# Bias rows made beside the gate, keys chosen in the mixers and in attention, experts with tokens stationary

## The edit

1. The stage `make_bias` is gone. The matmul of the bias table with the one-hot table now gives one row of 2184 values a head (5 matmuls in the gate stage, ahead of its own). The rows go to DRAM once, and DMAs copy each to 128 equal rows (8 for the sample). Attention over the prompt reads the skewed rows itself, head by head, with a semaphore for each pair of heads.
2. The mixers run two bisection steps behind each third unit of the first half (18 instead of 9), 14 in the second half, and then, one block of queries a unit, choose the prompt's keys. The masks are written over the scores, as 0 and -1; the identity that TensorE adds them with holds the large number.
3. The selection for the sample is cut in seven steps, which attention's VectorE program takes behind every second unit from unit 8.
4. The sample's share of the retention state moves from units 6, 7, 9, 10 to units 7, 10, 13, 16.
5. An expert's gate and up products have the tokens as stationary operand and 512 columns of weights as the moving one; the product h is turned by TensorE and copied by ScalarE. The down product of an expert comes behind the turns of the expert after it. Gate and up weights are loaded anew when the gate and up products are done, down weights when the down product is done.

```diff
 # gate
+            sp.dma_start(rb[:, :], S["rel_bias"]).then_inc(b_loaded, 16)
+            sp.dma_start(hot, S["c_onehot"]).then_inc(b_loaded, 16)
+            sp.wait_ge(b_taken, len(parts_b))
+            sp.dma_start(S["bias_rows"], rows).then_inc(b_stored, 16)
+            sp.wait_ge(b_stored, 16)
+            for h in range(H):
+                sp.dma_start(S["skew"][h], S["bias_rows"][h:h + 1, FIRST:FIRST + SEQ + P].to_broadcast([P, SEQ + P])).then_inc(skewed, 16)
+                sp.dma_start(S["skew_s"][h * DS:(h + 1) * DS, :], S["bias_rows"][h:h + 1, :PAST + 2 * DS].to_broadcast([DS, PAST + 2 * DS])
+                             ).then_inc(skewed, 16)
             sp.wait_ge(blank_ready, 1)
...
+            pe.wait_ge(b_loaded, 32)
+            for q, (a, n) in enumerate(parts_b):
+                if q >= 2:
+                    pe.wait_ge(b_taken, q - 1)
+                nc.tensor.matmul(psB[q % 2][:, :n], rb[:, :], hot[:, a:a + n], start=True, stop=True).then_inc(b_ready, 1)
             pe.wait_ge(w_loaded, 16)
...
 # mixers
-    halving_in = {u: n for n, u in enumerate(list(range(2, SECOND, 3)) + list(range(SECOND, SECOND + BISECT - TILES)))}
-    spread_round = {6: 0, 7: 1, 9: 2, 10: 3}
+    halving_in = {3 * p + 2: (2 * p, 2 * p + 1) for p in range(TILES)}
+    halving_in.update({SECOND + n - 2 * TILES: (n,) for n in range(2 * TILES, BISECT)})
+    CHOOSE = SECOND + BISECT - 2 * TILES
+    blocks = list(range(TOPK // P, NT))
...
+            def choose(i):
...
+                link(nc.vector.tensor_scalar(above, s, X["hi"][:, i:i + 1], None, ALU.is_gt, ALU.add, accum_out=found[:, i:i + 1]))
+                link(nc.vector.scalar_tensor_tensor(band, s, X["lo"][:, i:i + 1], above, ALU.is_ge, ALU.subtract))
+                link(nc.vector.tensor_scalar(left[:, i:i + 1], found[:, i:i + 1], -1.0, float(TOPK), ALU.mult, ALU.add))
+                link(nc.vector.tensor_tensor_scan(place, band, band, 0.0, ALU.add, ALU.max))
+                link(nc.vector.scalar_tensor_tensor(band, place, left[:, i:i + 1], band, ALU.is_le, ALU.mult))
+                link(nc.vector.scalar_tensor_tensor(X["mask"](i), band, -1.0, above, ALU.add, ALU.add))
...
-                if u in halving_in:
-                    if halving_in[u]:
-                        move_bounds(dve, halving_in[u] - 1)
-                    count_keys(dve, halving_in[u])
-            move_bounds(dve, BISECT - 1)
+                for it in halving_in.get(u, ()):
+                    if it:
+                        move_bounds(dve, it - 1)
+                    count_keys(dve, it)
+                if u == CHOOSE:
+                    move_bounds(dve, BISECT - 1)
+                if 0 <= u - CHOOSE < len(blocks):
+                    choose(blocks[u - CHOOSE])
...
 # prompt_attention
+        @block.sync
+        def _(sp):
+            sp.wait_ge(skewed, 16 * 2 * H)
+            for h in range(H):
+                src = S["skew"][h].rearrange("p l -> (p l)")
+                src = src[P - 1:P - 1 + P * (SEQ + P - 1)].rearrange("(p l) -> p l", l=SEQ + P - 1)[:, :SEQ]
+                sp.dma_start(T["bias"][:, h, :], src).then_inc(bias_loaded[h // 2], 16)
...
+                if u < PAIRS:
+                    dve.wait_ge(bias_loaded[pr], 32)
...
+                if u >= 8 and u % 2 == 0:
+                    choose_for_sample((u - 8) // 2)
...
 # experts
+                sp.wait_ge(g_ready, e - (RING - 1))
+                load_gate_up(sp, S, E, e, j)
                 sp.wait_ge(y_ready, e - (RING - 1))
-                load_expert(sp, S, E, e, j)
+                load_down(sp, S, E, e, j)
...
-                for m in range(2 * K2):
-                    w = wg if m < K2 else wu
-                    f = m % K2
-                    for k in range(KD):
-                        mm = nc.tensor.matmul(psG[:, b, m * CAP:(m + 1) * CAP], w[:, j, k, f * P:(f + 1) * P], xT[:, b, k, :],
-                                              start=(k == 0), stop=(k == KD - 1), skip_group_check=True)
+                for k in range(KD):
+                    mm = nc.tensor.matmul(psG[:CAP, b, :], xT[:, b, k, :], wgu[:, j, k, :], start=(k == 0), stop=(k == KD - 1))
                 mm.then_inc(g_ready, 1)
                 if not (isinstance(it, int) and e == NE - 1):
                     turn(it, j + 1)
+                if not at_start(it, j, 1):
+                    down(it, j - 1)
                 pe.wait_ge(h_ready, e + 1)
...
+                for f in range(K2):
+                    mm = nc.tensor.transpose(psG[:, b, f * CAP:(f + 1) * CAP], h[:, b, f * P:(f + 1) * P], A["identity"][:CAP, :CAP])
+                mm.then_inc(h_turned, 1)
```

More of the change, by code:

```diff
@@ L46 @@
 N_QI = IH * 64 + 64 + IH
+HOT = PAST + DS + P
 def rows_of(i):
@@ L188, in _, with gate @@
                 pool.wait_ge(xn_stored[1], 16 * (TILES // 2))
-def gate(nc, S, A, w, w_loaded, blank):
+def gate(nc, S, A, w, w_loaded, blank, skewed):
+    FIRST = PAST + DS - SEQ
     parts = [(b, t) for b in range(PAIRS) for t in (0, 4, NT)]
@@ L197, in gate @@
         z_ready, z_taken, blank_ready, cleared = sem("z_ready"), sem("z_taken"), sem("blank_ready"), sem("cleared")
+        rb = ctx.enter_context(nc.sbuf_tensor("gt_rb", [32, H], F32))
+        spare = A["w"][:, 0:2, :, :].rearrange("p c k n -> p (c k n)")
+        hot, rows = spare[:32, :HOT], spare[:H, HOT:2 * HOT]
+        psB = [ctx.enter_context(nc.psum_tensor(f"gt_psB{j}", [H, 512], F32)) for j in range(2)]
+        parts_b = [(a, min(512, HOT - a)) for a in range(0, HOT, 512)]
+        b_loaded, b_ready, b_taken, b_stored = sem("b_loaded"), sem("b_ready"), sem("b_taken"), sem("b_stored")
         block = ctx.enter_context(nc.Block())
@@ L226, in _ @@
         def _(act):
+            for q, (a, n) in enumerate(parts_b):
+                act.wait_ge(b_ready, q + 1)
+                nc.scalar.activation(rows[:, a:a + n], psB[q % 2][:, :n], ACT.Copy).then_inc(b_taken, 1)
             for q, (b, t) in enumerate(parts):
@@ L320, in mixers @@
     for q in range(TILES):
-        turns_in[SECOND + 3 * q + 2].append(("qa", q))
+        turns_in[SECOND + 3 * q + (3 if q < 2 else 2)].append(("qa", q))
         turns_in[SECOND + 3 * q + 3].append(("ka", q))
@@ L366, in mixers @@
         k_stored, v_stored, state_stored = sem("k_stored"), sem("v_stored"), sem("state_stored")
-        act_halve, begin_halving, count_keys, move_bounds = bisection(nc, sb, sem, X)
+        found, left = sb("found", [P, TILES]), sb("left", [P, TILES])
+        act_halve, begin_halving, count_keys, move_bounds, junk = bisection(nc, sb, sem, X)
         block = ctx.enter_context(nc.Block())
@@ L489, in update @@
             def update(q):
-                pe.wait_ge(su_taken, min(2 * q, PAIRS))
+                pe.wait_ge(su_taken, min(q, PAIRS))
                 if q > 1:
@@ L501, in sample_update @@
                     pe.wait_ge(su_taken, pr)
-                if pr == 2:
-                    pe.wait_ge(state_ready, 1)
+                    pe.wait_ge(state_ready, pr)
                 for hh in range(2):
@@ L523, in _ @@
                     update(p - 1)
-                if u in spread_round:
-                    sample_update(spread_round[u])
+                if u in (7, 10, 13, 16):
+                    sample_update((u - 7) // 3)
         @block.scalar
@@ L622, in _ @@
                     nc.scalar.activation(rms[:n, c, :], ssq[:n, c, :], ACT.Sqrt).then_inc(head_rooted[c], 1)
-                if u in halving_in:
-                    act_halve(act, halving_in[u])
+                for it in halving_in.get(u, ()):
+                    act_halve(act, it)
         @block.vector
@@ L742, in scale_heads @@
                 ins.then_inc(normed[c], 1)
+            def choose(i):
+                s = X["sc"](i)
+                n = s.shape[1]
+                above, band, place = junk[:, :n], junk[:, SEQ:SEQ + n], A["va"][:, 6:8, :].rearrange("p i w -> p (i w)")[:, :n]
+                link(nc.vector.tensor_scalar(above, s, X["hi"][:, i:i + 1], None, ALU.is_gt, ALU.add, accum_out=found[:, i:i + 1]))
[4 more added lines that the diff above has]
+                link(nc.vector.scalar_tensor_tensor(X["mask"](i), band, -1.0, above, ALU.add, ALU.add))
             for u in range(UNITS + 1):
@@ L774, in _ @@
                     spread_values(0)
-                if u in (7, 8, 10, 11):
-                    pr = (7, 8, 10, 11).index(u)
+                if u in (8, 11, 14, 17):
+                    pr = (u - 8) // 3
                     move_sample_state(pr)
@@ L1014, in move_bounds @@
         dve.wait_ge(dve_step, base + STEPS)
[L1016 to L1045, removed]
@@ L1048, in make_bias @@
[L1048 to L1124, removed]
-            dve.wait_ge(loaded, 32)
-            nc.vector.tensor_copy(rep[:, :, :], rb[:, :].unsqueeze(2).to_broadcast([32, H, P])).then_inc(spread, 1)
-            nc.vector.tensor_copy(rep_s[:, :, :], rb[:, :].unsqueeze(2).to_broadcast([32, H, DS])).then_inc(spread, 1)
```

(132 more changed lines are left out.)

5 lines of the change are left out of this document (1 added, 4 removed).

## The program it belongs to

```python
# which keys a query attends to
s = einsum("bthd,bsd->bths", qi, kidx) * IDX_DIM ** -0.5
score = einsum("bths,bth->bts", relu(s), wi)
score = where(key_pos <= q_pos, score, -inf)
_, idx = top_k(score, k_top)                       # k_top = 256
# attention over the kept keys
logits = einsum("bthd,btkhd->bthk", q, kg) * HEAD_DIM ** -0.5
logits = logits + swapaxes(rel_bias[_rel_bucket(q_pos - idx)], -1, -2)
p = softmax(where(valid, logits, -1e30))
out = einsum("bthk,btkhd->bthd", p, vg)
# experts: 1024 -> 256 -> 1024
h = silu(einsum("nd,edf->nef", uf, w_gate)) * einsum("nd,edf->nef", uf, w_up)
y = einsum("nef,efd->nd", h * combine[:, :, None], w_down)
```

## Baseline

| what | before |
|---|---|
| median of three runs | 1846.77 us |
| the profiled execution: its own time, its span | 1846.16 us, 1844.3 us |
| TensorE busy in the span | 1558.7 us (85%) |
| VectorE, ScalarE, GpSimd busy | 754.1, 507.8, 169.1 us |
| granted TensorE clock, mean | 0.89 |
| 32 matmuls of 512 columns in a row in the mixers (717.40 us) | 13.90 us |
| experts, 1500 to 1600 us: TensorE busy, DMA share, GB/s | 98.35 us, 0.96, 343 |

### Profiler output for the unedited kernel

The page is one execution under the profiler, slowest core; times in us unless marked ns, Lnnn a source line. Parts: engine busy times, 40 slices in busy tenths (PEclk is TensorE's granted clock), DMA queues, the critical chain, the costliest instruction groups (busy, mean ns, idle before and its releaser), DMA issues. The chain is left out here.

```text
span 1844.3 us, 23259 instructions
## 1 busy us (share of the span) xinstructions
PE 1558.7 (85%) x8837; PEld 944.4 (51%) x8851; DVE 754.1 (41%) x1908; ACT 507.8 (28%) x950; POOL 169.1 (9%) x226
## 2 busy tenths in 40 slices
PE   4998889799999998869968989799709999999950
PEld 3564225355544444336634556455307777777740
DVE  4006333556566884877754545122241111111104
ACT  3015222233356774236632223000100111111100
POOL 0001000000000000000021332000041000000004
PEclk7999578899989999579978999899858999999975
DMA  7404120010120000500039887484107999999728
GB/s 222 159 5 131 57 69 1 0 24 0 59 85 15 23 27 30 189 24 1 1 97 371 360 341 304 137 303 156 63 2 234 343 339 337 339 339 341 267 95 299
DMA packets 152589, 285.38 MB, mean 155 GB/s; under 512 B 36720, under 2 KB 106000, under 8 KB 144144
## 3 DMA queue, kind: packets, MB, share of 16 engines
q1 hardware_dynamic: 127536, 164.28, 26.5%
q0 software_dynamic: 21264, 106.88, 15.5%
q10 hardware_dynamic: 3696, 12.98, 1.8%
HBM read 237.79 MB, written 46.19 MB: 154 GB/s over the span
## 5 line engine op out<-in xcount | busy, mean ns | idle before, releaser
L414 PE MATMUL x_psZ<-w,uT 128*128 128x512 f32 (+1 forms) x864 | 391.4, 609 | 6.3 <-PEq L63 6.3
L414 PEld LDWEIGHTS x_psZ<-w,uT 128*128 128x128 f32 (+1 forms) x864 | 159.9, 190 | 210.5 <-issue 208.5
L1973 DVE TENSOR_TENSOR e_hT<-e_gate,e_psG 128x192 f32<-128x192 f32 x32 | 11.3, 353 | 330.9 <-ACT e_gate L1940 330.9
L1580 PE MATMUL o_ps<-o_w,k_mixT 128*128 128x512 f32 (+1 forms) x288 | 129.4, 604 | 6.2 <-DMA o_w<-in_w_out 6.2
L1915 PEld LDWEIGHTS e_psG<-e_xT,e_wg 128*128 128x128 f32 x1024 | 121.5, 195 | 16.7 <-issue 16.7
L1925 PE MATMUL e_psY<-e_wd,e_hT 128*96 128x512 f32 x256 | 117.6, 602 | 6.4 <-DVE e_hT L1973 2.7
L1915 PE MATMUL e_psG<-e_xT,e_wg 128*128 128x96 f32 x1024 | 121.0, 277 | 0.7 <-DVE e_xT L1962 0.7
L1915 PE MATMUL e_psG<-e_xT,e_wu 128*128 128x96 f32 x1024 | 119.6, 275 | 0.0
L1915 PEld LDWEIGHTS e_psG<-e_xT,e_wu 128*128 128x128 f32 x1024 | 116.9, 192 | 0.0
L998 DVE TENSOR_SCALAR_CACHE_REDUCE x_junk<-sc,x_mid 128x384 bf16<-128x384 f32 (+3 forms) x128 | 109.2, 909 | 1.1
L1357 PE MATMUL s_psK<-k_identity,s_ring 128*128 128x128 f32 x512 | 80.9, 304 | 30.5 <-DMA s_ring<-in_cache_k,k_quarter_id 12.7
(11 more groups left out here) (335 smaller groups left out, 2133.8 us busy)
## 6 DMA issues: line engine op xcount, KB each, us to landing
e_wg<-in_w_gate SPq DMA_DIRECT2D x32, 1024.0 KB, 6.0
e_wu<-in_w_up SPq DMA_DIRECT2D x32, 1024.0 KB, 9.2
e_wd<-in_w_down SPq DMA_DIRECT2D x32, 1024.0 KB, 11.3
w<-in_w_in SPq DMA_DIRECT2D x6, 2048.0 KB, 8.3
y_rows<-e_y ACTq DMA_DIRECT2D x32, 384.0 KB, 6.5
y_rows<-sc SPq DMA_DIRECT2D x16, 512.0 KB, 5.9
skew<-b_row SPq DMA_DIRECT2D x8, 576.0 KB, 3.1
n_x<-in_x_prompt SPq DMA_DIRECT2D x8, 512.0 KB, 4.1
```

Source lines behind the costliest of these rows:

```text
L414: mm = nc.tensor.matmul(psZ[u % 2][:rows_of(i), :], A["uT"][:, k, cols_of(i)], w[:, c, k, :], start=(k == 0), stop=(k == KD - 1))
L1580: mm = nc.tensor.matmul(ps[:n, i % 2, half * 512:(half + 1) * 512], A["mix"](i)[:, k, :], w[:, k, half * 512:(half + 1) * 512], start=(k = ...
```

## Measured

Faster: a run takes 3.7% less time than it did.

The kernel takes 1778.19 us after the change (median of four runs, 1773.46 to 1781.90) against 1846.26 us before: the ratio is 0.9626, with a 95% interval of 0.9611 to 0.9640. That is 68 us less, where 37 were forecast.

A forecast was written before the change was run, and what follows sets the result against it. The prediction took TensorE to bound most stages, bias and selection excepted. Its terms, -59 + 11 + 2 + 8 + 6 - 5, gave -37 us: 1809 us, range 1787 to 1832.

The forecast's parts named there:

- the largest term: Between mixers and attention: removing the bias and selection stage saves about 59 of the 66.7 us.
- the mixers' term: Mixers' first half: nine more bisection steps, two in a row, fit VectorE but in bursts that can hold transposes: 8 us longer.
- Attention: Attention over the prompt: the sample's selection adds some 15 us to VectorE, partly exposed: 6 us longer.
- The experts: Expert loop: 512-column matmuls save about 0.15 us an expert, 5 us in all; weight transfers allow little more.
- the wait for h: Expert loop: the wait for the product h is hidden after the change; no separate size given.
- The boundary: Mixers to attention: one boundary of about 4 us remains, plus a few microseconds for the first pair's bias rows to land.
- the gate: Gate stage: five bias matmul pairs ahead of the gate matmuls wait for the one-hot table: about 11 us with the load.
- the choice of the prompt's keys: Mixers: choosing the prompt's keys replaces later bisection steps and should be hidden, at no cost.
- The clearing of rows behind the copies: Behind the bias product: broadcast copies and the clearing of rows share a queue, given 2 us.

## Afterwards

### Why the prediction was wrong

The kernel was forecast 37 us faster and came out 68 us faster. The direction and the largest term were right. The sum was wrong by 31 us, and the mixers alone were: forecast 8 us longer, they came out 23.5 us shorter. The errors of the other terms nearly cancel.

- **The main cause of the measured outcome is the order of work in the mixers.** Two small moves between units, which the sum did not price, are worth some 32 of the 68 us: with both undone the changed kernel takes 1814.0 us instead of 1778.2. The sample's state update spread over units 7, 10, 13, 16 alone took the kernel before from 1848.6 to 1829.5 us; two turns of attention's q one unit later alone took it to 1835.9 us. The stage that is gone comes next: from the last projection to attention's first score it is 6.9 us instead of 70.0, but its work costs again elsewhere: about 13 us in the gate stage, 11 us by the bisection steps moved to the mixers' first half (measured alone), 20 us by the sample's selection in attention (1758.3 us without it, against 1778.2). About 19 us net are left of 63. The expert loop brings the rest, 15 us measured alone.
- **The step that failed** was the mixers' term, "The mixers' first half gets nine more halvings, two in a row [...] 8 us". It priced the added bisection steps and put the two moves at nothing, without a reason. It read a stretch in which TensorE was full, from 400 to 535 us, and took the mixers to be full throughout. TensorE waited there four times, 6.5 and 6.6 us for VectorE's operand of the state update, 3.6 and 4.0 us for ScalarE to empty a turned tile, and the granted clock fell with these waits (0.85 from 310 to 370 us, 1.00 with the update moved). The diff moves exactly these pieces. The bisection steps' own cost was well sized: 8 us forecast, 11 measured.
- **Attention was mis-sized**: 6 us forecast, 21 measured. The selection's VectorE passes add up to some 21 us in the trace after, where about 15 had been put down (the same selection took 19.0 us in the trace before), and almost none of that is hidden, since each pass stands in VectorE's list ahead of the next bias addition, for which the next scores wait. The pass that writes the sample's mask was taken at 4.72 us; rewritten with two operands it takes 9.25 us.
- **The experts were mis-sized**: 5 us forecast, 13.3 measured in the trace and 15 alone. An expert wins 0.47 us, not 0.15: two turns of the product h cost 0.17 us, not 0.3, and the wait for h, named as hidden but given no price, had been worth another 0.3.
- **The boundary, the gate and the choice of the prompt's keys were right**: 59 us forecast for the stage, 63 measured less 2.3 for the landing of the bias rows; 11 forecast for the gate, 12 to 14 measured. The clearing of rows behind the copies, forecast at 2 us, cost nothing that shows. Choosing the prompt's keys in the mixers was forecast as hidden, and is: with both moves undone the changed kernel's mixers take 495.3 us, and 495.2 with the moved bisection steps alone.
- **That the changed kernel with the mixers' old order took 1814.0 us, near the forecast of 1809, is in part luck.** The terms' errors cancel there (attention was put 15 us too low, the gains of experts and stage some 8 and 4 us too low); what moved the time out of the range is the order of work.

### What to carry to other kernels

Price every line of a diff that moves work between units, however small: look up in the trace whether the bottleneck engine waits at that place, over the whole stage and not in one full stretch of it. A wait of TensorE is worth more than its own length where the clock falls with it; here 13.1 us of waits were worth 19 us. And work put into the list of an engine that stands in a chain is not hidden by that engine's idle share: a long pass should be cut, or put where the next link is far, as in the mixers' last units, where VectorE was busy for 9.6 of 38 us (that was not tried).

### What the runs showed of the hardware

- **The clock fell with short waits, and in one place without a wait.** TensorE ran at the upper of its two levels (2.4 GHz, granted clock 1.00) through the mixers from 310 to 370 us when it had no wait, and at a mean of 0.85 when it had two of 6.5 us; behind a wait of 3.6 us sixteen small matmuls took 3.67 instead of 1.90 us. The Trainium skill (TensorE: Matmul & The Clock Gate, "What's actually happening") describes two states, 1.2 and 2.4 GHz, set by how busy the array has been; the durations here, near double behind a wait, agree. A wait is not the only way down: from 290 to 310 us of the kernel before the granted clock was 0.66 on average although TensorE was busy for 19.94 of the 20 us, about half of them with 128 matmuls of eight columns each.
- **A pass that regroups its columns was slow.** The pass that writes the sample's mask puts 2048 columns into a new order: as the kernel writes its loops, it reads in order and writes in steps of 128 elements (256 bytes). With one float32 operand it took 4.72 us before, with two bf16 operands 9.25 us after, over 64 rows each. In order, the one-operand operation took 0.69 us over 128 rows of 1024 elements (before), and a pass with two operands 2.40 us over 64 rows of 2112 (after). The Trainium skill (SBUF — State Buffer, "Door 1: The DMA port swizzle") says that each access that crosses to a new line of 16 bytes pays a penalty; writes in steps of 256 bytes do so at every element. Both passes write in the same steps, so that alone does not say why the second took twice as long; no run here varied it, and the cause stays open.
